# Running the gate projection and five of six pairs of the dilated attention in one interleaved order

## The chip, the cores and the metric

The kernel runs on all 8 cores of one Trainium2 chip. Each core computes one of the 8 sequences of the batch on its own; nothing passes between cores. The time is that of the slowest core, in microseconds (us) of the device. A profile is one execution, told for its slowest core.

## The reference

The kernel computes one encoder block for a sequence of 4096 tokens of width 1024:

```python
h = rms_norm(x);  qa ka va | qn kn vn | ga gn = h @ w_in
# A: 3 groups of 4 heads, dilations 1, 4, 16, band |key - query| <= 64 in the dilated index
s = where(valid, q.k / 8, -inf);  p = exp(s - m);  out = p @ v / sum(p)
y_a = sum over groups of softmax(lse)[g] * out[g]          # then @ w_dil_branch
y_b = neighbourhood_attention(qn, kn, vn, rpb)             # 8 heads, then @ w_na_branch
x = x + (sigmoid(ga) * y_a + sigmoid(gn) * y_b) @ w_out
x = x + expert_choice_ffn(rms_norm(x))                     # 16 experts of 512 tokens each
```

The kernel leaves out the maximum and adds numerators and denominators of the three groups before one division, which gives the same `y_a`.

## The kernel before

Each engine runs its own list of instructions in order, and semaphores (`wait_ge`) join the lists. The stages follow each other on every engine: A and B (norm, transposes, `h @ w_in`), C (dilated attention), D (neighbourhood attention), E (branches, gates, output projection, router), then the experts.

**Stage B** goes through items of `itemsB`. An item is one PSUM bank `psA` (ring of 4) filled by 8 matmuls (`B_mm_pe`, L495, or L491 for values). The last kinds of items are the 64 value items of the neighbourhood attention (from `VN0`) and then the 128 gate items ('g'). A value item is cast into `vst`; SyncE stores four of them at a time to DRAM (`vn_store`, issued at L393). A gate item is 8 matmuls of 512 columns; ScalarE applies Sigmoid from PSUM into a half of a staging buffer `stg` (L608, ring of 7, so 14 items), and SyncE stores two items at a time (`B_store`, L741). The wait `stg_free` keeps an item out of a buffer whose store has not landed. `psA_free` keeps TensorE from a bank until it has been read. GpSimd issues DMAs that convert expert weights from f32 to bf16 in DRAM (`convert_next`, L231), paced by the `PACE` of the items, and the loads of `w_in`.

**Stage C** has six pairs of heads, in the order of dilation 16, 4, 1, 16, 4, 1, with 16 steps each (`itemsC`). A step is 256 keys of two heads: 4 score matmuls (L874), 4 matmuls that add the band mask of -30000 into the same PSUM banks `sps` (L879), one Exp on ScalarE of up to 2x512 columns into `pt` (L929), and matmuls that add values and ones into `yo` and `do` (L901). TensorE issues step i's scores and mask ahead of step i-1's values. Every two steps a window of 512 queries ends and VectorE moves it into `yacc` and `dacc` (L955, L956, L961, L962). In the pairs of dilation 1 it instead adds the window to them (L970, L971), ScalarE makes the reciprocal of the denominator by Ln and Exp (L937, L941) and VectorE multiplies (L978). The queries and keys of a pair (`qD`, `kD`, 1 MB each) have two buffers, so the load of pair n+2 is issued when pair n's scores are done (`C_load_pair`, L822 and L823). `C_begin_loads` issues the first pair's load after gate item 16 and waits there for all stores of `vst`.

**Stage D** starts when stage C's exponentials are done; SyncE loads its queries, keys and values `Vn` (32 DMAs, L839) during stage C.

## Time and profile before

| | |
|---|---|
| median of 3 runs | 2233.84 us (2226.07 to 2317.06) |
| profiled execution | 2224.22 us |
| its span, slowest core | 2222.3 us; all cores 2194.5 to 2222.3 us |
| busy: TensorE, weight load | 2021.1 us (91%), 1112.7 us (50%) |
| busy: VectorE, ScalarE, GpSimd | 925.8, 987.1, 595.9 us |
| chain that ended last | PE 74%, DVE 7%, issue 5%, ACT 4%, SyncE's queue 4%, DMA 3% |
| gate items of stage B | from 548 to 786 us of the span |
| stage C | from 786 to 957 us |
| stage D | from 957 to 1141 us |

PE is TensorE's matmuls, PEld its weight loads, DVE VectorE, ACT ScalarE, POOL GpSimd, SPq the DMA queue of SyncE. A line such as L879 is one of the kernel above. The chain of waits goes back from the last instruction to what released it each time. A row with "x4" merges four equal instructions: its start is the first one's, so the distance between the starts of two rows is the time that the first kind of work held the engine.

### The profile page before, as it was taken

How to read it: one execution, taken by the hardware profiler on the slowest of the kernel's cores; microseconds unless marked ns; L12 is line 12 of the kernel's file. 1: busy time of each engine (PE TensorE's matmuls, PEld its weight loads, DVE VectorE, ACT ScalarE, POOL GpSimd, SP SyncE). 2: the span in 40 equal slices, each digit the busy share in tenths (PEclk: the TensorE clock that was granted, in tenths of full speed). 3: DMA queues.
4: the chain of work that ended last, by engine and by line, in shares of the span. 5: the costliest groups of instructions: out<-in, count | busy, mean ns of one | idle time of the engine just before them, and what ended most of it. 6: DMA issues, size and time to landing. Idle time of an engine off the chain costs nothing.

```text
span 2222.3 us, 43715 instructions; the slowest of 8 cores (2194.5 to 2222.3 us)
## 1 busy us (share of the span) xinstructions
PE 2021.1 (91%) x15059; PEld 1112.7 (50%) x15059; DVE 925.8 (42%) x1524; ACT 987.1 (44%) x1692; POOL 595.9 (27%) x706
## 2 busy tenths in 40 slices
PE   5999997998799998988889999549999999999997
PEld 4964443466344445554456666334444444444443
DVE  4558994441000025454467776553232223222210
ACT  5557776861223346676634444312222222222232
POOL 4336662111111110111133332203223231323221
PEclk9999998999999999999999999659999999999999
DMA  9659999999999996768766775746669979799994
GB/s 247 190 82 131 145 142 151 149 155 138 168 156 163 165 196 162 178 93 173 147 120 213 248 245 173 208 96 189 190 185 180 291 137 244 189 211 198 241 163 66
DMA packets 168228, 384.33 MB, mean 173 GB/s; under 512 B 14928, under 2 KB 58192, under 8 KB 157520
## 3 DMA queue, kind: packets, MB, share of 16 engines
q0 software_dynamic: 85856, 170.56, 52.4%
q1 hardware_dynamic: 69776, 198.40, 31.4%
q10 hardware_dynamic: 12384, 12.58, 1.8%
q8 instruction: 128, 2.10, 0.4%
q14 instruction: 84, 0.69, 0.1%
HBM read 401.03 MB, written 163.58 MB: 254 GB/s over the span
## 4 chain that ended last, share of the span: by engine, by line
PE 74%; DVE 7%; issue 5%; ACT 4%; SPq 4%; DMA 3%; POOL 1%; another core or an unknown queue 1%; DVEq 0%; ACTq 0%; POOLq 0%
PE ps_psA L495 15%; PE ps_psG L1753 10%; PE ps_psG L1759 10%; PE ps_psG L1775 10%; PE ps_psX L1349 5%; PE ps_psA L491 4%; SPq L393 4%; PE ps_psE L1366 2%; PE ps_sps L874 2%; DMA sgT<-sb_stg 2%; PE ps_sps L879 2%; PE ps_spn L1125 2%; PE ps_psE L1364 1%; DMA sb_wbf<-w_in 1%; PE ps_tpF L1337 1%
## 5 line engine op out<-in xcount | busy, mean ns | idle before, releaser
L495 PE MATMUL ps_psA<-sb_hT,sb_wbf 128*128 128x512 bf16 x2304 | 528.2, 381 | 28.6 <-ACT sb_stg L608 15.4
L495 PEld LDWEIGHTS ps_psA<-sb_hT,sb_wbf 128*128 128x128 bf16 x2304 | 225.9, 98 | 295.7 <-issue 36.3
L1852 DVE TENSOR_TENSOR sb_actT<-sb_sa,ps_psG 128x512 bf16<-128x512 f32 x128 | 88.0, 688 | 476.4 <-PE ps_psG L1759 449.7
L1753 PE MATMUL ps_psG<-sb_xinT,sb_wgu 128*128 128x512 bf16 x1024 | 243.5, 381 | 1.0 <-DVE sb_xinT L1824 1.0
L1759 PE MATMUL ps_psG<-sb_xinT,sb_wgu 128*128 128x512 bf16 x1024 | 242.2, 379 | 0.0
L1775 PE MATMUL ps_psG<-sb_wdn,sb_actT 128*128 128x512 bf16 x1024 | 223.6, 379 | 1.2 <-DVE sb_actT L1852 1.2
L1799 ACT ACTIVATE sb_sa<-ps_psG 128x512 f32<-128x512 f32 x128 | 76.4, 597 | 319.4 <-PE ps_psG L1753 319.4
L1687 POOL DMA_INDIRECT out<-sb_yst,sb_idx_all x64 | 101.8, 1591 | 288.7 <-ACT sb_yst L1815 263.3
L491 PE MATMUL ps_psA<-sb_wbf,sb_hT 128*128 128x256 bf16 x1280 | 149.2, 277 | 17.5 <-DMA sb_wbf<-w_in 13.5
L1759 PEld LDWEIGHTS ps_psG<-sb_xinT,sb_wgu 128*128 128x128 bf16 x1024 | 100.4, 98 | 121.3 <-issue 0.8
L1753 PEld LDWEIGHTS ps_psG<-sb_xinT,sb_wgu 128*128 128x128 bf16 x1024 | 99.3, 98 | 119.6 <-issue 3.0
L1775 PEld LDWEIGHTS ps_psG<-sb_wdn,sb_actT 128*128 128x128 bf16 x1024 | 99.4, 98 | 118.8 <-issue 1.7
L1815 ACT ACTIVATE sb_yst<-ps_psG,sb_gate_all 128x512 f32<-128x512 f32 x128 | 87.9, 687 | 138.5 <-PE ps_psG L1775 135.9
L608 ACT ACTIVATE sb_stg<-ps_psA 128x512 bf16<-128x512 f32 x128 | 75.1, 597 | 162.2 <-PE ps_psA L495 118.4
L491 PEld LDWEIGHTS ps_psA<-sb_wbf,sb_hT 128*128 128x128 bf16 x1280 | 131.6, 112 | 29.4 <-issue 19.1
L1677 POOL DMA_INDIRECT sb_xg<-h,sb_idx_all x64 | 69.8, 1091 | 264.9 <-DVE sb_idx_all L1626 226.8
L705 POOL TENSOR_TENSOR sb_t<-sb_qnb,sb_cosT 128x512 f32<-128x512 bf16 x96 | 111.9, 1166 | 71.0 <-DVE sb_stg L679 65.3
L1264 POOL TENSOR_TENSOR sb_mT<-sb_m,sb_m 128x256 bf16<-128x256 f32 x128 | 91.7, 726 | 143.7 <-DVE sb_m L1302 143.2
L1151 ACT ACTIVATE sb_ptn<-ps_spn 128x930 bf16<-128x930 f32 (+8 forms) x128 | 101.0, 809 | 56.0 <-PE ps_spn L1125 56.0
L955 DVE COPY sb_dacc<-ps_do 128x512 f32<-128x512 f32 x16 | 11.1, 692 | 274.8 <-PE ps_do L901 274.8
L614 ACT ACTIVATE sb_sqb<-ps_psA 128x512 bf16<-128x512 f32 x160 | 95.5, 597 | 52.1 <-PE ps_psA L495 46.0
L929 ACT ACTIVATE sb_pt<-ps_sps 128x1024 bf16<-128x1024 f32 (+2 forms) x96 | 89.1, 929 | 59.7 <-PE ps_sps L879 59.1
(164 smaller groups left out, 3094.4 us busy)
## 6 DMA issues: line engine op xcount, KB each, us to landing
sb_wgu<-wcv SPq DMA_DIRECT2D x40, 1024.0 KB
sb_xt<-x SPq DMA_DIRECT2D x64, 512.0 KB, 6.1
wcv<-w_gate POOLq DMA_DIRECT2D x80, 256.0 KB, 14.2
qkT<-sb_stg SPq DMA_DIRECT2D x80, 256.0 KB, 15.0
wcv<-w_up POOLq DMA_DIRECT2D x80, 256.0 KB, 13.8
wcv<-w_down POOLq DMA_DIRECT2D x80, 256.0 KB, 16.4
sb_wdn<-wcv SPq DMA_DIRECT2D x20, 1024.0 KB
sgT<-sb_stg SPq DMA_DIRECT2D x64, 256.0 KB, 14.9
```

Of the source, the lines that this page charges most:

```text
L491: ins = e.matmul(ps[:, 0:CW], lhsT=tok(hT[:, c, :]), rhs=wb_[:, c, :], start=(c == 0), stop=(c == 7))
L495: ins = e.matmul(ps[:], lhsT=wb_[:, c, j * 128:(j + 1) * 128], rhs=hT[:, c, tb * 512:(tb + 1) * 512], start=(c == 0), stop=(c == 7))
L614: e.activation(out=sqb[q % 3][:], in_=ps[:], func=AF.Square).then_inc(b_sq, 1)
L705: e.tensor_tensor(out=t1[d % 2][:], in0=qnb[d % 3][:], in1=cosT[:, tb * 512:(tb + 1) * 512], op=ALU.mult).then_inc(b_t1, 1)
L929: e.activation(out=pt[i % 3][:, :, f:t], in_=sps[i % 2][:, :, f:t], func=AF.Exp, scale=0.125).then_inc(c_exp, 1)
L1151: e.activation(out=ptn[G % 6][:, :, 0:w], in_=spn[G % 2][:, :, 0:w], func=AF.Exp, scale=0.125).then_inc(d_exp, 1)
L1264: e.tensor_tensor(out=mT[tb % 2][:, ob, hf * 256:(hf + 1) * 256], in0=m1[q % 2][:], in1=m2[q % 2][:], op=ALU.add).then_inc(e_mT, 1)
L1349: ins = e.matmul(psX[ch][:], lhsT=mT[tb % 2][:, c, a * 128:(a + 1) * 128], rhs=WO[:, c, ch * 512:(ch + 1) * 512], start=(c == 0), stop=(c ...
L1687: e.indirect_dma_start(out=out_d, out_offset=bass.IndirectOffsetOnAxis(ap=idx_all[:, x, sc:sc + 1], axis=0), in_=yst[sc][:], in_offset=Non ...
L1753: ins = e.matmul(pa[:], lhsT=wgu[2 * k_][:, c, fsl], rhs=xT[:, c, :], start=(c == 0), stop=(c == 7))
L1759: ins = e.matmul(pu[:], lhsT=wgu[2 * k_ + 1][:, c, fsl], rhs=xT[:, c, :], start=(c == 0), stop=(c == 7))
L1775: ins = e.matmul(psG[i % 5][:], lhsT=aT[:, fc, sc * 128:(sc + 1) * 128], rhs=wdn[k_][:, fc, ch * 512:(ch + 1) * 512], start=(fc == 0), sto ...
```

## The change

Stages B (its gate items) and C (its first five pairs) become one stage with one list `order`, which all engines follow. Its entries are 's' (scores of a step), 'g' (a gate item) and 'p' (values of a step). The values of step i-2 follow the scores of step i. Between them stand one or two gate items. After the last scores of each of the first four pairs stand 8 gate items. The sixth pair has no gate items: they have run out in the fifth pair one step ahead of its end.

The mask matmuls are gone. The constant `B_DMASK` holds 1 and 0, and VectorE multiplies it into `pt` after the Exp (`c_m`); the values wait for that. The scores of the first five pairs have one buffer (`sps[1]`), as the gate items use the banks of `sps[0]` as a ring of two. A gate is Tanh of half its argument on ScalarE into `th` (f32, ring of two) and 0.5 + 0.5 times that on VectorE into `stg`, of which the gates use four buffers (8 items).

The memory map is new. `qD` and `kD` have one buffer for the first five pairs, loaded when the pair before has its last scores; the first one is loaded at `VN0`. The second buffer lies where the weights of the projection lie, and is loaded for the sixth pair when all gate items are multiplied. `yacc` lies over `vst`, so the first window waits for all stores of `vst`. `Vn` lies over `hT` and is loaded behind the sixth pair's load. The constants `cst` are loaded after the gates. The reciprocal is worked out in place in `dsum`. The rest of the diff moves tiles and semaphore waits to fit.

```diff
-    b[:, B_DMASK:B_DMASK + 512] = (((q2 >= pk) & (q2 - pk <= 128)) - 1.0) * 30000.0
+    b[:, B_DMASK:B_DMASK + 512] = (q2 >= pk) & (q2 - pk <= 128)
...
-ARENA = 28288
+ARENA = 23712
...
-        NSTG, NVST = 7, 8
+        NSTG, NVST, NSTG_G = 7, 8, 4
         hT = at("hT", M_HT, [128, 8, S], BF16)
-        Vg = [at("Vg%d" % g, (M_V0, M_V1, M_V2)[g], [128, 32, 256], BF16) for g in range(3)]
+        Vg = [at("Vg%d" % g, (M_V0, M_V1)[g], [128, 32, 256], BF16) for g in range(2)]
+        V16 = at("V16", M_V2, [128, 2, 32, 128], BF16)
...
-        Vn = at("Vn", M_X, [128, 32, 512], BF16)
+        Vn = at("Vn", M_HT, [128, 32, 512], BF16)
...
-        vst = ring_at("vst", M_S, NVST, [128, 4, CW], BF16)
+        vst = ring_at("vst", M_X, NVST, [128, 4, CW], BF16)
...
+            g_ = n - GS
+            if g_ >= 2:
+                e.wait_ge(b_th, g_ - 1)
+            elif n >= 4:
                 psA_free(e, n - 4)
-            ps = psA[n % 4]
+            ps = psA[n % 4] if g_ < 0 else psA[g_ % 2]
...
+                if i == VN0:
+                    e.wait_ge(b_nrm, NQ)
+                    e.wait_ge(b_add, ND)
+                    for k in range(NSTG):
+                        e.wait_ge(stg_st[k], 16 * qd_st[k])
+                    C_load_pair(e, 0)
...
+        yacc = at("yacc", M_X, [128, S], F32)
+        dacc = at("dacc", M_X + 16 * K, [128, S], F32)
+        yAT = at("yAT", M_V2, [128, 2, S], BF16)
...
+        dsum = ring_at("dsum", M_S + 30 * K, 2, [128, 512], F32)
+        ysum = at("ysum", M_S + 34 * K, [128, 512], F32)
+        th = ring_at("th", M_S + 36 * K, 2, [128, 512], F32)
...
+        def steps_of_pair(pi, gs):
+            first, last = end_c[pi] - 16, end_c[pi] - 1
+            for i in range(first, last + 1):
+                order.append(('s', i))
+                mine = gs[i - first]
+                order.extend(('g', n) for n in mine[:1])
+                if i - 2 >= first:
+                    order.append(('p', i - 2))
+                if i < last:
+                    order.extend(('g', n) for n in mine[1:])
+                else:
+                    order.extend(('g', n) for n in mine[1:3])
+                    order.append(('p', last - 1))
+                    order.extend(('g', n) for n in mine[3:5])
+                    order.append(('p', last))
+                    order.extend(('g', n) for n in mine[5:])
+        todo = list(range(GS, NB))
+        n_c = 0
+        for pi in range(5):
+            gs = []
+            for k in range(16):
+                n_c += 1
+                if k == 15 and pi < 4:
+                    m_ = 8
+                else:
+                    m_ = 2 if n_c * 23 % 80 < 23 else 1
+                gs.append(todo[:m_])
+                del todo[:m_]
+            steps_of_pair(pi, gs)
+        assert not todo, len(todo)
+        for i in range(NF, NC_):
+            order.append(('s', i))
+            if i > NF:
+                order.append(('p', i - 1))
+        order.append(('p', NC_ - 1))
...
+        def BC_sp(e):
+            for (kind, i) in order:
+                if kind == 'g':
+                    n, ci, kd, j, tb = itemsB[i]
+                    nm, col0, off = chunks[ci]
+                    if tb % 2 == 1:
+                        e.wait_ge(b_sig, ng[n])
+                        B_store(e, n, sgT_d, SG_ROW[nm] + off + j * 128, tb)
+                    if n == NB - 1:
+                        e.wait_ge(b_mm, NB)
+                        C_load_pair(e, 5)
+                        D_load_pair(e, 0)
+                        vn_stored(e)
+                        for m in range(4):
+                            for a in range(8):
+                                e.dma_start(out=Vn[a * 16:(a + 1) * 16, :, :].rearrange("j (i m) c -> j m i c", m=4)[:, m],
+                                            in_=vn_d.rearrange("(i a m j) c -> a m j i c", a=8, m=4, j=16)[a, m]).then_inc(vn_ld, 16)
+                if kind == 's' and i + 1 in end_c.values() and i + 1 < NF:
+                    C_load_pair(e, (i + 1) // 16)
...
+            if i < NF and i >= 1:
+                e.wait_ge(c_exp, i)
+            elif i >= NF:
+                e.wait_ge(c_exp, i - 1)
+            sp_ = sps[1 if i < NF else i % 2]
...
+            e.wait_ge(c_m, n + 1)
...
-                    for s_ in range(2):
-                        for hf in range(2):
-                            ps_ = slice(64 * hf, 64 * hf + 64)
-                            ins = e.matmul(sp_[ps_, s_, f:t], lhsT=cstb[:, B_IDENT + 64 * hf:B_IDENT + 64 * hf + 64],
-                                           rhs=cstb[:, B_DMASK + f:B_DMASK + t], start=False, stop=True)
-                    ins.then_inc(c_s, 1)
...
+        def C_close_act(e, w):
+            z = z_of[w]
+            e.wait_ge(c_d, w + 1)
+            e.activation(out=dsum[z % 2][:], in_=dsum[z % 2][:], func=AF.Ln).then_inc(c_ln, 1)
+            e.wait_ge(c_ln, z + 1)
+            e.activation(out=dsum[z % 2][:], in_=dsum[z % 2][:], func=AF.Exp, scale=-1.0).then_inc(c_rd, 1)
+        def BC_act(e):
+            ended = []
+            for (kind, i) in order:
+                if kind == 's':
                     f, t = c_cols(i)
                     e.wait_ge(c_s, i + 1)
-                    e.activation(out=pt[i % 3][:, :, f:t], in_=sps[i % 2][:, :, f:t], func=AF.Exp, scale=0.125).then_inc(c_exp, 1)
...
+                    e.activation(out=pt[i % 3][:, :, f:t], in_=sps[1 if i < NF else i % 2][:, :, f:t], func=AF.Exp,
+                                 scale=0.125).then_inc(c_exp, 1)
+                    for w in ended:
+                        C_close_act(e, w)
+                    ended = []
+                elif kind == 'g':
+                    n = i
+                    e.wait_ge(b_mm, n + 1)
+                    if ng[n] > 2:
+                        e.wait_ge(b_sig, ng[n] - 2)
+                    e.activation(out=th[ng[n] % 2][:], in_=psA[(n - GS) % 2][:], func=AF.Tanh, scale=0.5).then_inc(b_th, 1)
+                else:
+                    for w in ended:
+                        C_close_act(e, w)
+                    ended = [w for w in closing if c_last[w][0] == i]
...
+        def C_window_dve(e, w):
+            g, hp = pairs[w // 8]
+            e.wait_ge(c_win, w + 1)
+            if w == 0:
+                vn_stored(e)
...
+        def BC_dve(e):
+            e.wait_ge(mask_ld, 16)
+            for (kind, i) in order:
+                if kind == 's':
+                    f, t = c_cols(i)
+                    e.wait_ge(c_exp, i + 1)
+                    e.tensor_tensor(out=pt[i % 3][:, :, f:t], in0=pt[i % 3][:, :, f:t],
+                                    in1=cstb[:, None, B_DMASK + f:B_DMASK + t].to_broadcast([128, 2, t - f]), op=ALU.mult).then_inc(c_m, 1)
+                elif kind == 'g':
+                    n, ci, kd, j, tb = itemsB[i]
+                    e.wait_ge(b_th, ng[n])
+                    stg_free(e, n, tb)
+                    e.tensor_scalar(out=stage(n, tb), in0=th[ng[n] % 2][:], scalar1=0.5, scalar2=0.5,
+                                    op0=ALU.mult, op1=ALU.add).then_inc(b_sig, 1)
+                else:
+                    for w in range(NWIN):
+                        if c_last[w][0] == i:
+                            C_window_dve(e, w)
+            C_product_dve(e, NWIN - 1)
...
+            load_gates(e, 0)
+            e.wait_ge(b_sig, NG)
+            e.dma_start(out=cst[:], in_=cst_d).then_inc(const_ld, 16)
```

## Rows read from the trace of the kernel before

**Rows 1.** Two stretches: length, busy us (count) of PE PEld DVE ACT POOL, clock
```profile
548.00:786.00 238.00, 222.59 (x1018) 99.89 (x1018) 0.00 (x0) 75.80 (x128) 33.66 (x63) 0.97 1.05 162
...
786.00:957.00 171.00, 153.55 (x2324) 85.55 (x2323) 78.89 (x108) 107.60 (x128) 16.96 (x33) 0.95 0.76 173
```
**Rows 2.** What TensorE waited for from 548 to 788: us in total, times, longest
```profile
PE ps_psA L495 <- ACT sb_stg L608: 15.4, 2, 11.4
```
**Rows 3.** Timeline of one step of dilation 16: start us, us, engine, line, what
```profile
804.17 0.90 PE L874 MATMUL ps_sps<-sb_qD,sb_kD 64*128 64x192 bf16 x4
...
805.00 0.52 PE L879 MATMUL ps_sps<-sb_cstb 128*64 128x384 bf16 x4
...
805.35 0.25 PE L901 MATMUL ps_yo<-sb_pt,sb_Vg 128*64 128x192 bf16 x2
...
805.79 0.90 PE L874 MATMUL ps_sps<-sb_qD,sb_kD 64*128 64x192 bf16 x4
```
**Rows 4.** Timeline, one step of dilation 4
```profile
910.78 0.57 PE L874 MATMUL ps_sps<-sb_qD,sb_kD 64*128 64x256 bf16 x4
...
911.27 0.57 PE L879 MATMUL ps_sps<-sb_cstb 128*64 128x448 bf16 x4
...
911.68 0.20 PE L901 MATMUL ps_yo<-sb_pt,sb_Vg 128*64 128x64 bf16 x2
...
912.24 0.57 PE L874 MATMUL ps_sps<-sb_qD,sb_kD 64*128 64x192 bf16 x4
```
**Rows 5.** Timeline, one step of dilation 1
```profile
942.13 0.39 PE L874 MATMUL ps_sps<-sb_qD,sb_kD 64*128 64x256 bf16 x4
...
942.45 0.62 PE L879 MATMUL ps_sps<-sb_cstb 128*64 128x512 bf16 x4
...
942.91 0.20 PE L901 MATMUL ps_yo<-sb_pt,sb_Vg 128*64 128x64 bf16 x2
...
943.47 0.39 PE L874 MATMUL ps_sps<-sb_qD,sb_kD 64*128 64x256 bf16 x4
```
**Rows 6.** Groups by shape, whole span: busy us, mean ns of one, idle before
```profile
L929 ACT ACTIVATE sb_pt<-ps_sps 128x1024 bf16<-128x1024 f32 x44 | 45.0, 1023 | 23.3 <-PE ps_sps L879 22.9
...
L937 ACT ACTIVATE sb_lndC<-sb_dsum 128x512 f32<-128x512 f32 x16 | 10.0, 623 | 1.9 <-DVE sb_dsum L970 1.9
...
L608 ACT ACTIVATE sb_stg<-ps_psA 128x512 bf16<-128x512 f32 x128 | 75.1, 597 | 162.2 <-PE ps_psA L495 118.4 <-DMA sgT<-sb_stg 43.7
...
L955 DVE COPY sb_dacc<-ps_do 128x512 f32<-128x512 f32 x16 | 11.1, 692 | 274.8 <-PE ps_do L901 274.8
...
L970 DVE TENSOR_TENSOR sb_dsum<-ps_do,sb_dacc 128x512 f32<-128x512 f32 x16 | 16.6, 1039 | 25.6 <-PE ps_do L901 25.4
...
L978 DVE TENSOR_TENSOR sb_yAT<-sb_ysum,sb_rdC 128x512 bf16<-128x512 f32 x16 | 11.0, 686 | 0.2 <-ACT sb_rdC L941 0.2
...
L1824 DVE COPY sb_xinT<-ps_tpG 128x1024 bf16<-128x1024 bf16 x32 | 22.1, 691 | 25.4 <-PE ps_tpG L1722 23.5
...
L537 DVE TENSOR_TENSOR sb_hT<-ps_tp,sb_g 128x1024 bf16<-128x1024 bf16 x32 | 39.2, 1224 | 25.4 <-PE ps_tp L568 24.9
```
**Rows 7.** The same view, table loads of ScalarE
```profile
L608 ACT ACT_TABLE_LOAD x1 | 1.3, 1283 | 1.9 <-PE ps_psA L495 1.9
...
L929 ACT ACT_TABLE_LOAD x1 | 1.3, 1283 | 0.7 <-PE ps_sps L879 0.7
```
**Rows 8.** Landing times of the DMAs of three tiles: sb_kD, sb_stg, sb_vst
```profile
DMA to landing us min/median/max: 9.4/10.4/24.7
...
DMA to landing us min/median/max: 4.8/14.9/31.7
...
DMA to landing us min/median/max: 20.2/26.6/33.4
```
**Rows 9.** Timeline of SyncE's DMA queue
```profile
571.56 17.83 SPq L741 DMA_DIRECT2D sgT<-sb_stg  x8
...
590.19 0.32 SPq L822 DMA_DIRECT2D sb_qD<-qkT  x1
```

More of the change, by code:

```diff
@@ L576, in B_pe @@
         def B_pe(e):
[L577 to L580 removed]
+            for i in range(NA_IN, GS):
+                B_mm_pe(e, i)
+                if NB1 <= i - 1:
                     n, ci, kd, j, tb = itemsB[i - 1]
@@ new lines, in C_pv_pe @@
+        def C_pv_pe(e, n):
+            pi, r, jj = itemsC[n]
+            g, hp = pairs[pi]
+            nblk = S // GD[g] // 128
+            e.wait_ge(c_m, n + 1)
+            for k, (a, f, w, win, o) in enumerate(c_pieces(n)):
+                first, last = c_first[win] == (n, k), c_last[win] == (n, k)
+                if first and win >= 2:
+                    e.wait_ge(c_y, win - 1)
+                    e.wait_ge(c_d, win - 1)
+                for bank, is_den in ((yo[win % 2], False), (do[win % 2], True)):
+                    for s_ in range(2):
+                        ps_ = slice(64 * s_, 64 * s_ + 64)
+                        if is_den:
+                            lhsT = ones64
+                        elif g == 2:
+                            lhsT = V16[:, hp, r * nblk + 2 * jj + a, s_ * 64:s_ * 64 + 64]
+                        else:
+                            hc = (2 * hp + s_) * 64
+                            lhsT = Vg[g][:, r * nblk + 2 * jj + a, hc:hc + 64]
+                        ins = e.matmul(bank[ps_, o:o + w], lhsT=lhsT, rhs=pt[n % 3][:, s_, f:f + w], start=first, stop=last)
+                if last:
+                    ins.then_inc(c_win, 1)
```

400 lines of the change are left out of this document (176 added, 224 removed).

## The prediction

> **What bounds the kernel now.** I read the page first. TensorE is busy 91% of the span and is three quarters of the chain that ended last, so time comes out only where TensorE works less or idles less. Then I cut the span at the change. The gate items take 238 us and stage C 171 us, together 409 us from 548 to 957 [rows 1]. In the first stretch VectorE does nothing, TensorE works 222.6 us, and nearly all of the rest is one wait for staging buffers, 15.4 us [rows 2]. In the second TensorE is busy 153.6 of 171 us.
>
> The timelines of single steps say what TensorE does in stage C. The distance between two starts of L874 is a step, and from L879 to L901 is the mask. Dilation 16: a step of 1.61 us with 0.35 of mask [rows 3]. Dilation 4: 1.46 with 0.41 [rows 4]. Dilation 1: 1.34 with 0.46 when nothing waits [rows 5]. The DMAs' landing times matter as much: a load of keys takes 9.4 to 24.7 us, a staging store 14.9 in the middle and 31.7 at most [rows 8].
>
> **The sum, part by part.** I replace the 409 us.
>
> *TensorE's work.* The gates stay: 222.6 us, or 1.74 an item. The steps of the five pairs without mask take 16 x 2 x (1.61 - 0.35) + 16 x 2 x (1.46 - 0.41) + 16 x (1.34 - 0.46) = 40.3 + 33.6 + 14.1 = 88.0 us. Where TensorE changes between gates and scores I add nothing, since inside the steps it changes form three times without a gap. Stage C has 17.4 us of idle time; most of it is waits that the gates will fill, and I keep 4 us.
>
> *What lies beside it.* ScalarE and VectorE per step, in dilation 16 and 4: an Exp of 1.02 at most, and 1.3 Tanhs of 0.60, taken as the Sigmoid's [rows 6]; that is 1.8 us. VectorE: a mask, 1.3 gate scalings of at most 0.69 (L955's size) and half of two window operations of 0.69, so 0.69 + 0.90 + 0.69 = 2.3 us. TensorE needs 1.05 + 1.3 x 1.74 = 3.3 us. With one buffer for scores, step i+1 waits for the Exp of i, about 1.4 us with its start, and a gate and a values part (1.74 + 0.43) stand between. So the new work costs nothing there. Without that cover every step would pay it.
>
> *The mask's price* isn't in the trace. L1824 moves 1024 contiguous bf16 elements in 0.69 us; L537 multiplies 1024 elements with an f32 operand in 1.22 [rows 6]. The new operation has both inputs and the output in contiguous bf16, so I take 0.69 and keep 1.22 for the range. The Trainium skill (VectorE: DVE Perf Modes, "The perf-mode tier table") has `tensor_tensor` of bf16 in SBUF at two elements a cycle, which is the lower value; its rate of one would be the upper.
>
> *The third pair (dilation 1) closes windows among gates.* Sigmoid needed a table load of 1.28 us, and so did the return from it to Exp and Ln [rows 7]. Tanh is not in the trace: it may share a table with Exp, with Ln, or with neither. I take it that Exp and Tanh share one, and Ln does not belong to it: then each window costs two loads. Two steps cost ScalarE 2 x 1.02 + 2.53 x 0.60 + 1.25 for Ln and Exp + 2 x 1.28 = 7.4 us, and TensorE 2 x 0.88 + 2.53 x 1.74 = 6.2 us. That is 1.2 us for 7.5 windows: 9 us; with no loads, 0. The Trainium skill (ScalarE: Activation LUTs, "Table sets: the hidden batching unit") puts exp and tanh in one set and ln with exp in another, which speaks against this place of the change: it is 16 loads by that page, too.
>
> *The first window.* `yacc` now lies over `vst`, so VectorE waits for all stores of values, with masks and gate scalings queued behind. SyncE issued its last such store just before 571.6, and got past the wait for their landing by 590.2 [rows 9]. The new stage starts at 546 in the same count and reaches the first window after 4 scores, 5 gates and 2 values, 3.3 + 8.7 + 0.9 = 13 us. VectorE stands from 559 to 590, 31 us. TensorE can run on for some three steps (gate banks, then the masks that it lacks), 10 us. So 21 us are lost, in place of the 15.4 of before; bounds 14 and 33.
>
> *The first load* now stands ahead of the value stores: 2 MB are 13 us at the 162 GB/s of [rows 1]. I charge half, 6 us (0 to 13).
>
> *The other loads.* One buffer means that pairs 2 to 5 load while 8 gates and 3 values parts run: 8 x 1.74 + 3 x 0.43 = 15.2 us. Landing lies between 9.4 and 24.7 [rows 8]; I take 17, since conversions and stores go on meanwhile: 2 us each, 8 in all (0 to 38). The sixth pair has no cover. Its load waits for the last gate to be multiplied and, in SyncE's queue, for that gate's store, hence for Tanh and scaling (1.3 us), and TensorE has only a scores and three values parts left (1.7 us). With the median landing of 10.4 it stands 10 us (9 to 24). The loads of stage D and the 32 of `Vn` queue behind it, but have the whole sixth pair to land.
>
> *The sixth pair* has no gates to hide VectorE. A window costs it 2 x 0.69 for masks and 1.04 + 1.04 + 0.69 for sums and product [rows 6], 4.15 us; eight and the ends are 35 us, where TensorE needs 14. With masks of 1.22 it is 44.
>
> GpSimd's conversions keep their pace; three more are issued by the end of stage C, worth nothing. The later stages have new addresses and the same work, 0.
>
> The sum is 222.6 + 88.0 + 4 + 21 + 6 + 9 + 8 + 10 + 35 = 403.6 us against 409: 5.4 us less. So the 28 us of masks and the idle time of stage C are won, and mostly given back in waits. The span becomes 2216.9, the execution 2219 against 2224.2 of the profiled one, which lies 10 us below the median of the three runs and agrees with the fastest, 2226.
>
> **Rivals.** *Everything is covered (faster).* Loads land in 9.4 to 15, the first window costs 14, Tanh forces no loads: 222.6 + 88 + 33 + 14 + 9 = 367, with execution at 2182. For it: four of six loads of before took about 10 us. Against it: those ran with half the conversions in flight.
>
> *Four staging buffers (slower).* In the burst of 8 gates an item needs the store of the item 8 earlier, 8 x 1.74 = 13.9 us before. VectorE would wait there, with the next pair's masks behind it. A store that lands as late as 31.7 us, because the load of 2 MB is on the same queue, costs 17.8 us at each of four places, 71 in all, in place of my 8: 2282. It decides a loss of over 2% from a landing of 28 us on. For it: with seven buffers the gates already waited 15.4 us. Against: the median is 14.9.
>
> *VectorE at full price.* Masks of 1.22 us lengthen the sixth pair by 9, and the late end of the other loads adds up to 20: 2228 to 2248.
>
> *Tanh and Exp in different tables.* Then every step loads twice: ScalarE takes 1.8 + 2.6 = 4.4 us where TensorE takes 3.3, 80 x 1.1 = 88 us more: 2300. Sigmoid behaved so [rows 7]. That page of the Trainium skill excludes it.
>
> **How the numbers follow.** A measurement of this kernel tells 2%, about 45 us, from no change. Chances: my sum 0.45; VectorE or the loads dearer 0.23, both within 2%; covered 0.18, of whose spread nearly all that passes 2180 is counted as faster; staging 0.11 and tables 0.03, slower. So faster 0.18, same 0.68, slower 0.14. The predicted time is 2219. The range, from 2176 to 2268, takes in the covered case with its spread at one end; at the other, 44 us of dearer masks and loads above 2224.
>
> **What would show it.** The stretch from the last value item to the first neighbourhood scores should be about 404 us. No L879 of masks; the mask on VectorE at 0.69 us. One wait of TensorE of some 20 us within 50 us of the stage's start, behind VectorE's first window; one of 10 us ahead of the sixth pair; under 5 us ahead of pairs 2 to 5; 16 more table loads in the third pair. The sixth pair at 35 us with VectorE nearly full. I am wrong if waits for `stg` stores stand in the middle of the stage, if table loads are as many as steps, or if scores among gates take longer than 0.3 to 0.8 us.

## The result: 1.3 to 1.9% slower

The changed kernel takes 2276.9 us at the median of four runs. In some runs the cores of one die show a lower clock and a longer time (here the fourth run, 2442.5 us, beside three of 2275.8 to 2277.1); they are left out of all ratios, and b_dvemask, whose profile fell into such a run, is read on its other die. The ratio to the kernel before is **1.0185, 95% interval 1.0156 to 1.0214**. Measured again, with five rounds, it was 1.0128 (1.0079 to 1.0176). The prediction was 2219 with 2268 as its upper end, so it was wrong, in size and in sign.

The page of the changed kernel, core 0, gives busy time by engine and then the chain that ended last:

```profile
PE 1998.1 (88%) x14489; PEld 1091.6 (48%) x14675; DVE 1036.2 (46%) x1748; ACT 1007.5 (44%) x1708; POOL 597.6 (26%) x706
...
PE 70%; DVE 7%; issue 6%; DMA 6%; ACT 5%; SPq 3%; POOL 1%; another core or an unknown queue 1%; DVEq 0%; ACTq 0%; POOLq 0%
```

TensorE works 23 us less than before, and its share of the chain falls from 74 to 70%, while that of the DMAs doubles from 3 to 6%. The masks are gone from TensorE, and something that loads or stores has taken more than their place.

The interleaved stage of core 0, cut at the first scores of each pair (length, busy us and count of PE PEld DVE ACT POOL, granted clock as a share of 2.4 GHz, DMA share, GB/s):

```profile
568.50:647.40 78.90, 71.04 (x463) 30.11 (x473) 28.76 (x58) 30.05 (x44) 10.19 (x19) 0.96 0.91 136
647.40:729.50 82.10, 66.27 (x542) 29.71 (x552) 32.00 (x60) 31.17 (x43) 10.21 (x19) 0.92 1.13 156
729.50:806.90 77.40, 65.69 (x580) 30.18 (x592) 41.34 (x65) 56.73 (x70) 10.35 (x19) 0.98 0.90 134
806.90:884.80 77.90, 70.55 (x474) 30.12 (x484) 30.60 (x61) 33.89 (x49) 9.81 (x19) 0.99 1.00 147
884.80:955.80 71.00, 53.16 (x481) 23.73 (x488) 28.27 (x52) 26.30 (x35) 9.87 (x19) 0.86 0.90 152
955.80:998.60 42.80, 26.01 (x372) 17.09 (x372) 26.21 (x35) 24.67 (x29) 1.57 (x3) 0.50 1.09 236
```

The sixth pair is the row to look at: 42.8 us, in which no engine works more than 26.2, at half clock. The fifth and the second pair end in long waits. What TensorE waited for in the stage (total, times, longest):

```profile
PE ps_sps L920 <- DMA sb_kD<-qkT: 38.6, 4, 16.0
PE ps_yo L945 <- DVE sb_ysum L1048: 15.2, 12, 1.9
PE ps_yo L945 <- DVE sb_pt L1056: 10.7, 10, 3.3
PE ps_psA L509 <- issue: 5.3, 32, 0.3
PE ps_psA L509 <- ACT sb_th L1001: 4.7, 6, 1.4
```

The 38.6 us for keys are 3.2, 14.2, 5.2 and 16.0 at the second, third, fifth and sixth pair. The gate items' own rows (one full pair, and the sum over the stage) say what TensorE works on them among scores:

```profile
806.90:884.80 77.90, 51.00 (x216) 20.03 (x224) 0.99 1.00 147
...
sum 430.10, PE 239.55 PEld 92.58; mean PE 39.93 PEld 15.43
```

The groups by shape (busy us, mean ns) of what the change added, answering [rows 6, 7]:

```profile
L1062 DVE TENSOR_SCALAR sb_stg<-sb_th 128x512 bf16<-128x512 f32 x128 | 55.2, 432 | 149.2 <-ACT sb_th L1001 123.3 <-DMA sgT<-sb_stg 25.2
...
L1056 DVE TENSOR_TENSOR sb_pt<-sb_pt,sb_cstb 128x1024 bf16<-128x1024 bf16 x44 | 30.3, 688 | 21.2 <-ACT sb_pt L991 21.2
...
L1001 ACT ACT_TABLE_LOAD x9 | 11.5, 1283 | 1.1 <-PE ps_psA L509 1.0
L981 ACT ACT_TABLE_LOAD x9 | 11.5, 1283 | 2.2 <-DVE sb_dsum L1038 2.1
```

**Where the time went.** The spans of one execution scatter, so I average the 8 cores of two executions of each kernel (us):

| | before | changed |
|---|---|---|
| up to the first value item | 473.9, 484.0 | 486.6, 477.8 |
| value items | 67.4, 68.4 | 73.7, 75.6 |
| gates and dilated attention | 399.3, 411.6 | 418.2, 411.3 |
| stage D | 183.9, 185.8 | 188.9, 188.5 |
| branches to router | 353.2, 352.4 | 354.2, 354.0 |
| experts | 730.2, 730.7 | 729.7, 729.9 |

The first row is chance: in both kernels some cores wait for weights of `w_in` there, up to 27 us, and others not at all (mean wait 7.1 and 15.9 before, 18.4 and 10.8 after). What the change does lies in the next three: 7, 9 and 4 us on the mean core. The 9 are the least certain, as the two executions of one kernel differ by 12 and 7 us in that row. The 7 are not all of one kind: waits for the last weights of `w_in` among the value items are 5.8 and 4.1 us, against 1.6 and 1.5 before, and waits for a cast buffer 8.8 and 11.7, against 8.2 and 9.3. The slowest core has more, as the waits for keys differ by core, from 21 to 39 us.

### The profile page after: what moved, and what is told of

Read it like the earlier page. It is cut to its first block, busy times and chain, and to the rows that moved or that the text cites. A ratio compares the mean times of both kernels' runs of the same rounds, so it can differ in the third digit from the quotient of the medians.

```text
span 2275.5 us, 43341 instructions; the slowest of 8 cores (2216.4 to 2275.5 us)
## 1 busy us (share of the span) xinstructions
PE 1998.1 (88%) x14489; PEld 1091.6 (48%) x14675; DVE 1036.2 (46%) x1748; ACT 1007.5 (44%) x1708; POOL 597.6 (26%) x706
## 4 chain that ended last, share of the span: by engine, by line
PE 70%; DVE 7%; issue 6%; DMA 6%; ACT 5%; SPq 3%; POOL 1%; another core or an unknown queue 1%; DVEq 0%; ACTq 0%; POOLq 0%
PE ps_psA L509 14%; PE ps_psG L1860 10%; PE ps_psG L1866 10%; PE ps_psG L1882 10%; PE ps_psX L1456 5%; PE ps_psA L505 4%; DMA sb_kD<-qkT 4%; SPq L406 3%; PE ps_psE L1473 2%; PE ps_sps L920 2%; PE ps_spn L1232 2%; POOL sb_t L709 1%; DVE sb_stg L684 1%; PE ps_psE L1471 1%; PE ps_tpF L1444 1%
## 5 line engine op out<-in xcount | busy, mean ns | idle before, releaser
L509 PE MATMUL ps_psA<-sb_hT,sb_wbf 128*128 128x512 bf16 x2229 | 542.9, 385 | 37.9 <-DMA sb_wbf<-w_in 25.4
L509 PEld LDWEIGHTS ps_psA<-sb_hT,sb_wbf 128*128 128x128 bf16 x2304 | 218.2, 99 | 312.3 <-issue 79.4
L1860 PE MATMUL ps_psG<-sb_xinT,sb_wgu 128*128 128x512 bf16 x992 | 239.2, 381 | 3.3 <-DVE sb_xinT L1931 1.4
L1866 PE MATMUL ps_psG<-sb_xinT,sb_wgu 128*128 128x512 bf16 x1010 | 239.1, 379 | 0.7
L1001 ACT ACTIVATE sb_th<-ps_psA 128x512 f32<-128x512 f32 x128 | 75.9, 597 | 142.5 <-PE ps_psA L509 134.9
L1062 DVE TENSOR_SCALAR sb_stg<-sb_th 128x512 bf16<-128x512 f32 x128 | 55.2, 432 | 149.2 <-ACT sb_th L1001 123.3
## 6 DMA issues: line engine op xcount, KB each, us to landing
qkT<-sb_stg SPq DMA_DIRECT2D x80, 256.0 KB, 16.8
wcv<-w_up POOLq DMA_DIRECT2D x80, 256.0 KB, 16.8
wcv<-w_down POOLq DMA_DIRECT2D x80, 256.0 KB, 13.7
```

Of the source, the lines that this page charges most:

```text
L509: ins = e.matmul(ps[:], lhsT=wb_[:, c, j * 128:(j + 1) * 128], rhs=hT[:, c, tb * 512:(tb + 1) * 512], start=(c == 0), stop=(c == 7))
L1860: ins = e.matmul(pa[:], lhsT=wgu[2 * k_][:, c, fsl], rhs=xT[:, c, :], start=(c == 0), stop=(c == 7))
L1866: ins = e.matmul(pu[:], lhsT=wgu[2 * k_ + 1][:, c, fsl], rhs=xT[:, c, :], start=(c == 0), stop=(c == 7))
```

## Experiments

The theories: (1) **late loads**: with one buffer for queries and keys, loads that GpSimd's conversions of expert weights slow down stand open at every pair; (2) **a ring of waits** sets the sixth pair; against them, (3) the granted clock, (4) the mask on VectorE wherever it stands, (5) mere amount of work. All ratios are to the kernel before on the same chip. On the chip of a_vfirst, a_best and b_noconv the changed kernel was measured too; the other runs can be set against it only by its 1.0128 to 1.0185, so differences of a few thousandths say little.

**The kernel before, once more (b_again).**

> The kernel before, unchanged, for one more trace of all eight cores. Theory 'chance': the waits of TensorE for loads of w_in ahead of the last value items are a matter of the execution, so some cores here show 20 to 27 us of them as the changed kernel's do, and the first value item for vst starts at 480 to 495 us on several cores. Theory 'change': the new memory map or order causes them; then this trace shows what the first one did, 0 to 22 us, mean 7, and first value items at 462 to 490 us.

Measured 2244.7 us; its stages stand in the table above. Theory "chance" holds: three cores wait 24 to 27 us for `w_in` ahead of the value items, and on six the first value item starts at 483 to 496 us. Differences of 0.3% must not be read from single profiles.

**The sixth pair's load under gates (a_six1).** The sixth pair uses the first buffer, and 8 gates stand in front of it too.

```diff
-            k_ = pi // 5
+            k_ = 0
...
-                if k == 15 and pi < 4:
+                if k == 15:
                     m_ = 8
```

> The changed kernel, but the sixth pair's queries and keys use the same buffer as the other five, their load is issued when the fifth pair has its last scores, and 8 gate items stand there too (20 fewer steps... the other steps carry correspondingly fewer: 13 of 75 instead of 22 have two). Theory 'uncovered load': TensorE's wait ahead of the sixth pair falls from 17 us to 0 to 5 us, its clock stays up at the pair's start, and the pair takes 35 us instead of 43; in all 15 to 25 us faster than the changed kernel, level with the kernel before (ratio 1.00 to 1.01). Theory 'DMA bound': the load lands no sooner relative to the work, all stages stretch, under 5 us.

Ratio 1.010 (1.0055 to 1.0145). On the mean core the waits for keys are 15.6 us, against 30.8 and 26.1 in two executions of the changed kernel (on core 6, 5.1 ahead of the sixth pair), and the stage takes 406.6, against 418.2 and 411.3. The sixth pair itself stays at 42.8 (core 6), where the theory had 35, so its load and its length are two losses. What the stage gains does not reach the end in this profile: the value items take 79.9 us and stage D 193.3 (four cores wait 4 to 9 us for `Vn`, now loaded later), and the three rows sum to 679.8, against 680.8 and 675.4.

**No conversions in the stage (a_noconv).** The 88 conversions that fall into the stage run at the end of stage D.

```diff
-                due += PACE[kind]
-                if due >= 3.8:
...
-                    convert_next(e, 1)
```

> The changed kernel, but GpSimd issues no weight conversions in the interleaved stage; they are issued at the end of neighbourhood attention with the others. Theory 'contention': the key loads land in 9 to 12 us instead of 17 to 28, TensorE's waits for them fall from 38 us (slowest core) to about 12 us, all at the sixth pair, and the stage is 25 us shorter; the conversions then press on the output stage, so the whole may be no faster. Theory 'queue order': the loads are late because they stand behind stores on SyncE's own queue; then they still land in 17 us or more and the waits stay above 30 us.

Stage E waits for them (516 us against 354), so the ratio, 1.0796, says nothing. The stage ahead of it does: 390.9 us on the mean core. On core 0 the DMA share of the first four pairs falls from 0.9 to 1.13 down to 0.22 to 0.43 and their granted clock is 1.0 throughout. The second pair:

```profile
631.30:697.40 66.10, 64.62 (x543) 29.35 (x552) 31.75 (x59) 31.06 (x43) 0.89 (x1) 1.00 0.35 101
```

The waits for keys are 12.1 us, all ahead of the sixth pair. Landing of `kD` on core 0, in the changed kernel:

```profile
DMA to landing us min/median/max: 16.9/19.2/27.8
```

and without conversions:

```profile
DMA to landing us min/median/max: 7.0/9.9/27.4
```

In a_again, a second execution of the changed kernel, core 0 shows a median of 15.6; the mean of the eight cores' medians is 18.3 and 17.5 with conversions and 10.3 without. The stores of SyncE's queue are the same in both, so queue order, the rival, is not what makes the loads late. The cover is about 15 us (for instance 20.2 of landing and 5.2 of wait), enough for a load without company and too little for one beside conversions. Two issuers share the DMA engines: the loads are SyncE's, the conversions GpSimd's. The Trainium skill (DMA: Bandwidth & Descriptors, "Queues, rings and completion order") has each DMA engine go round between the queues that have work, packet by packet; the longer landing agrees with that.

**The same for the kernel before (b_noconv).**

> The kernel before without conversions of expert weights during the gate items and stage C; what is left of them runs at the end of stage D, so stage E is longer, as in the run of the changed kernel without them, and only the stages ahead of it are compared. Theory 1 (the old order hides its loads and only the new one is exposed to the conversions): from the first gate to stage D 399 us in the profiled run (412 in a second one) becomes 380 to 395, the wait for staging buffers gone, nothing else; the changed kernel had gained 27 (418 to 391). Rival (both lose the same to conversions, and the comparison of the two orders does not depend on them): 372 to 382.

From the first gate to stage D 396.6 us, against 399.3 and 411.6. So conversions cost the old order 3 to 15 us and the new one 20 to 27 (390.9 against 411.3 and 418.2). Theory 1 had the difference right; its 380 to 395 was a little low. Without conversions the new order is the shorter one in this stage, by 6 us. But its value items still take 77.5 us against 66.6, and its stage D 190.5 against 184.5: over the three rows it is 658.9 against 647.7. With conversions the same rows differ by 20 us on the mean core, so the conversions account for about half of the loss, as far as one profile of each can tell; the rest stands in value items and stage D.

**Filler for the clock (a_warm2).** 64 matmuls without use in the sixth load's wait, and three in each step of the sixth pair.

```diff
+            if i > NF:
+                for _ in range(3):
+                    e.matmul(sp_[:, 0, :], lhsT=cstb[:, B_IDENT:B_IDENT + 128], rhs=cstb[:, 0:512], start=True, stop=True)
```

> The changed kernel with idle matmuls of 512 columns on a free bank, whose results are overwritten: 64 of them while TensorE waits for the sixth pair's load, and 3 ahead of the scores of each of its steps. Theory 'clock': the granted clock stays at 1.0 instead of 0.50 and the sixth pair takes 35 us instead of 43, and neighbourhood attention 5 us less: 10 to 15 us faster than the changed kernel. Theory 'VectorE': the pair is bound by VectorE and the waits in turn, and it stays at 40 us or more whatever the clock.

Ratio 1.0164 (1.0129 to 1.0199), as the changed kernel. The granted clock of the sixth pair rises from 0.50 to 0.82, and the pair takes 48.0 instead of 42.8 us. A higher clock alone does not shorten the pair. The run does not clear the clock by itself, as the fillers (three in each of 15 steps) hold TensorE too; a_lag2 and a_vfirst below say more.

**The mask back on TensorE (a_pemask).** What it changes is in the kernel before: -30000 added by four matmuls a step, no VectorE mask.

> The changed kernel with one part undone: TensorE adds the band mask of -30000 into the scores again, and VectorE has no mask. Theory 1 (the sixth pair is a loop of waits in which the VectorE mask stands between Exp and values; its 42.7 us are set by that loop): the sixth pair comes down to 28 to 33 us, as its window in the kernel before needs 2 x 1.34 us on TensorE and the reciprocal; the first five pairs grow by the 28 us of mask matmuls less what waits absorb, each by 4 to 6 us; in sum the interleaved stage is 5 to 20 us longer, ratio to the kernel before 1.020 to 1.028. Rival (the mask in front of the values costs the first five pairs too, because each step has only one buffer for scores): the pairs stay at 71 to 79 us, the stage becomes 5 to 15 us shorter than in the changed kernel, ratio 1.010 to 1.016.

Ratio 1.0178 (1.0095 to 1.0262), a little under the 1.020 to 1.028 of theory 1; the stage takes 430.4 us on the mean core, 12 and 19 more than the changed kernel, and the rival's shorter pairs did not come. On core 6 the first five pairs take 391.0 us against 371.2, and the sixth 36.0 against 42.7. VectorE's mask is thus worth some 20 us under gates, where [rows 3 to 5] give 32 for 80 steps (the prediction wrote 28), and costs 7 without them. The pair is still 3 us above the range expected for it: the mask is a part of the ring, not all of it. In the kernel before, with the same masks on TensorE, the sixth pair takes 31.0 us:

```profile
925.20:956.20 31.00, 24.06 (x456) 14.24 (x454) 18.64 (x23) 23.80 (x30) 4.74 (x9) 1.00 0.80 161
```

The 5 us between are not traced to a cause. One difference is that the new memory map has one `ysum` buffer where the kernel before has two, so the product must stand between `dsum` and the next `ysum`; no run gives the second one back.

**VectorE's mask in the old order (b_dvemask).** One part of the change alone: gates and stage C stay apart.

```diff
-                            e.matmul(sp_[:, s_, o:o + q1 - q0], ..., start=(a == 0), stop=False)
-                    for s_ in range(2):
-                        for hf in range(2):
-                            ... cstb mask matmuls
+                            ins = e.matmul(sp_[:, s_, o:o + q1 - q0], ..., start=(a == 0), stop=(a == 1))
...
-                    e.wait_ge(c_exp, n + 1)
+                    e.wait_ge(c_m, n + 1)
```

> The kernel before with one part of the change alone: no mask matmuls in its stage C, VectorE multiplies the mask into the exponentials, and the values wait for that; gates stay a stage of their own. Theory 1 (without gates between them the scores, Exp, mask and values of a step form a loop of waits): stage C does not get shorter by the 35 us of mask matmuls; a step of dilation 16 and 4 goes from 1.6 and 1.5 us to 1.7 to 2.1, the last pair to 40 us and more; stage C 165 to 200 us against 171, ratio 1.000 to 1.015. Rival (VectorE hides the mask): stage C 140 us, ratio 0.985 to 0.99.

Ratio 1.0057 (1.0031 to 1.0083). Its stage C on core 4, same columns as above, and TensorE's waits in it:

```profile
779.20:971.30 192.10, 149.33 (x1929) 92.25 (x1928) 131.07 (x203) 108.57 (x127) 16.74 (x32) 0.56 0.76 163
```
```profile
PE ps_yo L897 <- DVE sb_pt L946: 27.1, 57, 2.3
PE ps_yo L897 <- DVE sb_ysum L980: 12.9, 12, 1.4
```

Without the mask matmuls, 39 us by [rows 3 to 5] for 96 steps (the expectation had 35), the stage takes 192 us; with them it took 171 on core 6 [rows 1] and 178 on the mean core of b_again. TensorE waits for masks at 57 of 96 steps, and its clock, 0.95 before, is granted at 0.56. It is busy 149.3 us where it was busy 153.6 with the masks [rows 1]: at the low clock the fewer matmuls take nearly as long, and the idle time grows from 17 to 43 us. In these runs the mask pays only where other work stands between Exp and values.

**Values two steps behind in the sixth pair (a_lag2).**

```diff
-            if i > NF:
-                order.append(('p', i - 1))
+            if i > NF + 1:
+                order.append(('p', i - 2))
```

> The changed kernel with the values of the sixth pair two steps behind its scores instead of one, as in the other five pairs. Theory 1 (a loop of waits, not VectorE's 26 us of work, sets the sixth pair's 42.7 us): the mask is a step ahead of the values then; waits of values for pt (7.4 us) go, the pair takes 30 to 37 us, the ratio is 0.003 to 0.005 lower than that of the changed kernel (1.0185). Rival (the loop runs over ysum, the product and the reciprocal, and the mask is no part of it): the sixth pair stays at 40 to 44 us.

Ratio 1.0087 (1.0058 to 1.0117), but the sixth pair takes 40.8 us, not 30 to 37: my form of theory 2 missed. The waits for `pt` went (0.3 us left) and came back as waits for `ysum` (15.3). The timeline of core 6 shows why (start, us, engine, line):

```profile
957.45 1.02 DVE L1048 TENSOR_TENSOR sb_ysum<-ps_yo,sb_yacc 128x512 f32<-128x512 f32 x1
958.40 0.68 DVE L1056 TENSOR_TENSOR sb_pt<-sb_pt,sb_cstb 128x1024 bf16<-128x1024 bf16 x1
958.73 0.22 PE L945 MATMUL ps_yo<-sb_pt,sb_Vg 128*64 128x64 bf16 x2 [3.23 <-DVE sb_ysum L1048]
...
958.91 0.61 PE L920 MATMUL ps_sps<-sb_qD,sb_kD 64*128 64x256 bf16 x4
959.45 0.26 PE L945 MATMUL ps_yo<-sb_pt,sb_Vg 128*64 128x64 bf16 x2
...
959.62 1.02 ACT L991 ACTIVATE sb_pt<-ps_sps 128x1024 bf16<-128x1024 f32 x1 [1.43 <-PE ps_sps L920]
...
960.75 0.69 DVE L1056 TENSOR_TENSOR sb_pt<-sb_pt,sb_cstb 128x1024 bf16<-128x1024 bf16 x1 [1.67 <-ACT sb_pt L991]
...
961.36 1.02 DVE L1038 TENSOR_TENSOR sb_dsum<-ps_do,sb_dacc 128x512 f32<-128x512 f32 x1
962.29 0.69 DVE L1015 TENSOR_TENSOR sb_yAT<-sb_ysum,sb_dsum 128x512 bf16<-128x512 f32 x1
963.09 1.02 DVE L1048 TENSOR_TENSOR sb_ysum<-ps_yo,sb_yacc 128x512 f32<-128x512 f32 x1
```

Read it as a ring. `ysum` frees a bank at 958.5; only then can TensorE go on with values (958.73) and, behind them in its queue, scores (958.91). Exp follows, then the mask at 960.75. The window's sums could have started when the values that begin at 959.45 had ended the window, but in VectorE's queue they stand behind that mask, so `dsum` starts at 961.36, and after the product `ysum` at 963.09. One round is 5.64 us. The next three are 5.69, 5.70 and 5.69, and in the changed kernel itself (core 0) they are 5.70 to 5.72: one wait became another, and the round stayed. Of the round, TensorE holds only 958.73 to 959.62, 0.9 us at half clock; at full clock it would be some 0.45 us shorter, by my estimate from these rows, under 4 us over eight windows. The clock is at most a part of the 10 us at stake.

**The window ahead of the mask (a_vfirst).** As a_lag2, but VectorE takes the ended window before the mask of the step two further on.

```diff
+            mine = list(order)
+            for k in range(len(mine) - 1):
+                if mine[k][0] == 's' and mine[k][1] >= NF + 2 and mine[k + 1] == ('p', mine[k][1] - 2):
+                    mine[k], mine[k + 1] = mine[k + 1], mine[k]
```

> The changed kernel with the values of the sixth pair two steps behind the scores and, in VectorE's order of that pair, the window that those values end ahead of the mask of the step issued before them. In the run with two steps alone, sums stood behind that mask: ysum, values, scores, Exp, mask, dsum, product, ysum in a ring of 5.6 us. Theory 1 (this ring sets the sixth pair): with mask, Exp and scores outside of it, it is dsum 1.03, product 0.69, ysum 1.03 and about 1.6 steps of TensorE, and VectorE is busy 4.1 of each window: the pair takes 32 to 37 us against 42.7 and 40.8. Rival (it is VectorE's or TensorE's throughput, or the clock at 0.5): 39 to 43 us.

The sixth pair of core 0:

```profile
929.70:962.00 32.30, 21.03 (x372) 14.20 (x372) 26.30 (x35) 23.72 (x29) 1.57 (x3) 0.71 1.04 235
```

42.8 us become 32.3 with the same instructions in another order. Core 6 shows the same 32.3. Four windows in the middle of the pair, from `ysum` to `ysum`, first in the changed kernel (core 0), then here (core 6):

```profile
970.89:993.74 22.85, 13.44 (x192) 8.65 (x192) 15.47 (x20) 13.23 (x17) 1.04 (x2) 0.50 1.14 220
```
```profile
943.54:960.48 16.94, 10.74 (x192) 7.30 (x192) 15.46 (x20) 13.52 (x18) 1.04 (x2) 0.75 1.06 237
```

VectorE does the same 15.5 us of work in both; it fills 68% of the time in the ring and 91% in the new order. Theory 2 holds in its second form, and (3) falls as the cause of this pair's length: the clock came back without fillers when the waits went. Ratio 1.0094 (1.0062 to 1.0127), on the chip where the changed kernel measured this:

> The changed kernel as it is, on the chip of the other three runs. Theory 1 (its loss is a property of the kernel): ratio 1.012 to 1.020, within the interval first measured, 1.0156 to 1.0214. Rival (a part of the 1.85% came from where and when the first measurement ran; two variants that moved single stages by 2 to 4 us had measured 1.008 and 1.009): ratio 1.005 to 1.012.

1.0128 (1.0079 to 1.0176): the loss is the kernel's. The two intervals overlap, so its size is known only as 1.3 to 1.9%.

**No conversions around the loads (a_pause).** The same number of conversions, but none from step 12 of a pair to the end of its 8 gates, at the first four loads.

```diff
+                if kind == 's':
+                    near = i % 16 >= 12 and i < end_c[3]
+                if near:
+                    continue
-                if due >= 3.8:
+                for _ in range(min(2, int(due / 3.8))):
```

> The changed kernel with the same conversions of expert weights, but none from step 12 of each of the first four pairs to the end of its eight gates (about 30 us, in which the next pair's queries and keys load); what is due is caught up in the rest of the pair, at up to two per item. Theory 1 (the conversions in flight make the loads of keys late): landing of kD at the four boundaries falls from 17 to 28 us to 9 to 15, the waits of scores for kD there from 5 to 22 us in sum to under 5, the interleaved stage is 8 to 15 us shorter, ratio 1.011 to 1.015; stage E stays at 354. Rival (only the amount counts, and the catching up delays stores and loads elsewhere by as much): ratio 1.016 to 1.022.

Ratio 1.0077 (1.0039 to 1.0115). The median landing on core 0 is 14.9 us, against 19.2 and 15.6 in the two executions of the changed kernel, but on the mean core the waits for keys (28.1 us) and the stage (414.0) lie between the two executions of the changed kernel (30.8 and 26.1; 418.2 and 411.3). On core 0 the second and fourth pairs are shorter (72.2 and 72.7 us against 82.1 and 77.9), the first and fifth longer (83.9 and 75.7 against 78.9 and 71.0), the fifth being the one with the most conversions (26 GpSimd instructions against 19). In this profile the gain is moved rather than made, and theory 1 missed its 8 to 15 us of the stage. The ratio lies below both ranges expected, 1.011 to 1.015 and 1.016 to 1.022, and no row of the profile shows where that would come from. That the amount of traffic counts, not only its place, is the likely reading with a_noconv beside it; the run can't tell a gain of a few us from none.

**All repairs (a_best).** The sixth pair as in a_six1, with values two steps behind and its mask on TensorE, the pause at five loads, and the first pair's load behind 24 value items.

> All repairs together: the sixth pair in the first buffer, with 8 gates in front of it; no conversions around the five loads; the first pair's load behind 24 of the 64 value items; values of the sixth pair two steps behind, its mask by TensorE, VectorE has none there. Theory 1 (the loss is the sum of late loads, the value-item stage and the sixth pair's ring): value-item stage 68 to 72 us against 74 to 80; waits for keys under 10 us in sum; sixth pair 28 to 33; interleaved stage 390 to 400 against 418, ratio 0.990 to 1.003. Rival (the loads wait for something else, or the stage's first five pairs set it alone): ratio 1.005 to 1.012.

Ratio 1.005 (1.001 to 1.009). The stage takes 387.6 us on the mean core, below the 390 to 400 of theory 1; waits for keys are 10.0. The ratio is just above theory 1's 0.990 to 1.003, and three of its parts missed: the value items still take 76.3 us (68 to 72 expected), stage D 194.1 (on core 3 23 us of it are a wait for `Vn`), and the sixth pair with TensorE's mask 34.0 to 35.5 (28 to 33 expected), worse than a_vfirst. With the first load behind 24 value items the waits for `w_in` among them are gone (0.3 us on the mean core), so that load is what delays these weights; waits for a cast buffer are 16.2 us in their place.

**16 buffers for the value items (a_vst16).**

```diff
-        NSTG, NVST, NSTG_G = 7, 8, 4
+        NSTG, NVST, NSTG_G = 7, 16, 4
```

> The changed kernel with 16 buffers for the casts of value items instead of 8 (they lie over the tables of sines and cosines, whose 32 KB hold them all). Theory 1 (the 8 us more of the value-item stage are waits for a buffer whose store is late behind the load of the first pair): no wait for buffers is left, the stage takes 60 to 66 us against 75.6, the waits of TensorE for ScalarE's cast into sb_vst (10 to 22 us) are gone, ratio 0.003 to 0.006 lower than the changed kernel's 1.013. Rival (the stage waits for w_in or for its weights as soon as it is faster): 70 us and more, and the waits are for sb_wbf.

The value items take 62.5 us instead of 73.7 and 75.6, and no wait for a cast buffer is left, as theory 1 had it. But the ratio is 1.0178 (1.0155 to 1.0200), no better, where theory 1 had it 0.003 to 0.006 lower, and the stage behind them takes 436.9. The first pair of core 0 now takes 95.6 us, and the waits of VectorE and of TensorE in it are:

```profile
DVE sb_dacc L1028 <- DMA vn<-sb_vst: 27.9, 1, 27.9
```
```profile
PE ps_yo L945 <- DVE sb_pt L1056: 20.4, 1, 20.4
```

This is the wait that the prediction put at 21 us: `yacc` lies over `vst`, so the first window needs all stores of values. On the eight cores it is 10 to 25 us, 18 at the mean; in the changed kernel as it is, the 8 buffers hold the value items back, and it is 0 to 8. Whoever removes the first wait meets the second.

**The repairs that worked (a_best2).** 16 buffers, a_six1, the pause at five loads, and a_vfirst's order.

> The repairs that worked, together: 16 cast buffers, sixth pair in the first buffer with 8 gates in front of it, no conversions around the five loads, and in the sixth pair values two steps behind with windows ahead of masks on VectorE. Theory 1 (the three losses add up): value-item stage 60 to 66 us, interleaved stage 383 to 388 (first repair run: 387.6), stage D 188 to 195, ratio 0.995 to 1.001. Rival (what is won ahead of stage D is lost again in waits for Vn in stage D or for w_in): stage D over 200 or ratio 1.003 to 1.008.

Ratio 1.0102 (1.0080 to 1.0123): value items 64.0, the stage 404.7, stage D 199.7. Theory 1 had only the value items right, and the loss is larger even than the rival's 1.003 to 1.008, in the rival's direction. The wait of a_vst16 at the first window is in the stage (18 us on the mean core). Core 5 shows the last link:

```profile
PE ps_yb L1212 <- DMA sb_Vn<-vn: 27.6, 1, 27.6
```

With the sixth pair shorter, the 4 MB of `Vn` and the queries and keys ahead of them in SyncE's queue don't land in time for stage D. No version here beats the kernel before.

Of the five theories, (1) and (2) hold, each for a part; (3) and (4) fall; (5) too, as TensorE works 23 us less in all than before.

## Why the prediction was wrong

Against core 0 of the profiled execution, the stage's 397.6 us (403.6 less the 6 of the value items) became 430.1:

| term | predicted | measured |
|---|---|---|
| gate items | 222.6 | 239.6 |
| scores and values of five pairs | 88.0 | 87.2 |
| smaller waits, table loads of the third pair | 4 + 9 | 18.7 |
| first window, on TensorE | 21 | 3.3 |
| loads of pairs 2 to 5 | 8 | 22.6 |
| load of the sixth pair | 10 | 16.0 |
| sixth pair | 35 | 42.8 |

The smaller waits are the remainder; among them are 4.7 us for Tanh, 5.0 for `ysum` ahead of the sixth pair and 5.3 that the profile puts down to issue. The terms that were too low come to 51 us, and the first window was 18 too high: that it took away a third of the error was luck. The steps, one by one:

**The step that failed most is the loads.** I took a landing of 17 us and charged 2 at each boundary. The cover of 15.2 was about right. The landing was 19.2 at the median and 27.8 at most, and one late load alone cost 14.2: the spread costs more than the median. For the sixth pair I took the median of 10.4 on one core [rows 8], and it landed after 17.3; of the other seven cores of that execution six show 15.0 to 16.8 and one 12.1. Where keys are loaded a pair ahead such lateness is mostly hidden (no core of that execution waits for keys in stage C, and two of b_again's do, 4.3 and 13.7 us); in the new order it is the price.

**"Where TensorE changes between gates and scores I add nothing"** failed as well. An item takes 1.82 us at nearly full clock (51.00 for the 28 items of the fourth pair) against 1.74, about 10 us for 128. TensorE works 326.7 us in the five pairs where the prediction had 310.6; in a_noconv, with the clock at 1.0 in four of them, it works 318.8. So some 8 of the 16 us come with the alternation and 8 with the pairs whose clock was granted at 0.86 to 0.98 after waits.

**The sixth pair** was costed as VectorE's work, 35 us. The price of that work was about right: VectorE is busy 15.5 us in four windows, where 4.15 each make 16.6. What the prediction left out is that this order can't keep VectorE at it: the ring sets the pair, 5.7 us a window and 42.8 in all. The order of a_vfirst keeps VectorE at work 91% of the time and reaches 32.3.

**The first window** cost TensorE 3.3 us, not 21. On core 0 the stores had landed 23 us after the stage's start (568.5 to 591.8), where I had 44 (546 to 590). The value items, held back by their buffers, take a part of that; a_vst16 gives the wait back. The 6 us for the first load stand against 7 more in the value items on the mean core.

**Stage D at 0** missed 4 us. On core 0 it is 10 (194.0 against 184.1): its waits for VectorE and ScalarE are as before, but TensorE works 160.4 us in it instead of 155.0, at a granted clock of 0.90 against 0.94, and 6.5 us instead of 0.8 stand under issue. Why is not shown.

**Right** were the mask at 0.69 us (0.688 for 1024 columns), which agrees with the two elements a cycle that the Trainium skill (VectorE: DVE Perf Modes, "The perf-mode tier table") has for such operands, and the table loads: 18, where I had 16 for the third pair, and none from step to step, so Exp and Tanh share a table and Ln is outside of it. The Trainium skill (ScalarE: Activation LUTs, "Table sets: the hidden batching unit") puts them so too. The rival of four staging buffers happened only in its first half: gate scaling waited 25.2 us for stores, but TensorE's waits for a gate bank are 4.7 us in all, 1.4 at most.

The upper end, 2268, held dearer masks and loads, and no doubt at all about the largest term, the gates. With 1.82 us an item, 22.6 and 16.0 us for the loads and 42.8 for the sixth pair the same sum is 403.6 + 10 + 14.6 + 6 + 7.8 = 442 us, 33 above the 409; less the 17.7 of the first window it is 424. The starting point was low as well: 2224.2 is 10 us below the median of its three runs, and 1.0185 times 2224.2 is 2265, just under the upper end. So the time passed the range partly by that choice; the sign was wrong whatever the start.

## What to carry to other kernels

Work moved off the busiest engine is won only where something stands between producer and consumer: the same mask was worth 20 us under gates, and cost 7 us in the sixth pair as it was ordered and 14 to 21 in the old stage C. When double buffers are given up for space, read the landing times of all cores and with the traffic that will be beside them, not the median of one core. And in a stretch where no engine is full, follow one round from a buffer's release back to itself; the order in one engine's queue may be all that is wrong with it.

## What the runs showed of the hardware

A load of 1 MB of keys lands in 9.9 us at the median without conversions beside it (a_noconv, core 0) and in 19.2 or 15.6 with them (two executions of the changed kernel, core 0), from the same place in the program. TensorE's granted clock goes to half, 0.50 to 0.58, in a pair where it works 24 to 26 of 43 us in pieces, and it comes back to 0.71 when the same instructions take 32 us; filler matmuls bring it to 0.82 and the pair to 48 us. Matmuls of 512 columns that alternate with short ones of other shapes take 1.82 us for eight against 1.74 in a row, at a clock granted at 0.99 and 0.97.
